# A hybrid decoder block on eight cores: third x tile loaded later, two-part pooling, two-part last down tile

**Profiler page.** The page is one execution under the profiler, slowest core; times in us unless marked ns, Lnnn a source line. Parts: engine busy times, 40 slices in busy tenths (PEclk is TensorE's granted clock), DMA queues, the critical chain, the costliest instruction groups (busy, mean ns, idle before and its releaser), DMA issues.

```text
span 1029.9 us, 19582 instructions; the slowest of 8 cores (1021.1 to 1029.9 us)
## 1 busy us (share of the span) xinstructions
PE 972.8 (94%) x6912; PEld 645.9 (63%) x6912; DVE 673.1 (65%) x992; ACT 527.5 (51%) x969; POOL 89.7 (9%) x175
## 2 busy tenths in 40 slices
PE   2689999999999999999899999999999999999993
PEld 1456666666666666666566666666666666666661
DVE  4687354535755998994359775453575599899146
ACT  3453322235587887864445322223557788885131
POOL 3110211100101011001010010000010100000000
PEclk9789999999999999999899999999999999999997
DMA  9998699811764675318589929550186463331225
GB/s 226 170 171 140 96 173 157 131 20 22 110 116 59 110 115 86 57 29 161 128 134 222 221 39 164 87 83 1 22 121 105 70 109 52 56 58 30 43 41 123
DMA packets 29391, 104.44 MB, mean 101 GB/s; under 512 B 3312, under 2 KB 6512, under 8 KB 27760
## 3 DMA queue, kind: packets, MB, share of 16 engines
q0 software_dynamic: 24336, 86.06, 52.6%
q1 hardware_dynamic: 4960, 17.12, 6.5%
HBM read 176.57 MB, written 8.39 MB: 180 GB/s over the span
## 4 chain that ended last, share of the span: by engine, by line
PE 88%; DMA 4%; DVE 3%; issue 2%; ACT 1%; POOL 0%; DVEq 0%; ACTq 0%; SPq 0%; POOLq 0%
PE ps L347 75%; PE ps L415 13%; DMA ring<-w_ada 3%; DMA aS<-xT 1%; DVE aG L937 1%; DVE aT L898 1%; PE ps L355 1%; DVE aS L985 1%; ACT aH L595 0%; ACT L571 0%; DVE aS L974 0%; POOL aX L1216 0%; ACT aH L698 0%; ACT L617 0%; DVE aH L1076 0%
## 5 line engine op out<-in xcount | busy, mean ns | idle before, releaser
L347 PE MATMUL ps<-aH,ring 128*128 128x342 bf16 (+1 forms) x4416 | 660.4, 309 | 8.3 <-ACT aH L698 3.5
L347 PEld LDWEIGHTS ps<-aH,ring 128*128 128x128 bf16 x4416 | 428.6, 97 | 225.8 <-issue 9.0
L415 PE MATMUL ps<-aG,ring 128*128 128x342 bf16 (+1 forms) x1056 | 155.5, 309 | 0.0
L415 PEld LDWEIGHTS ps<-aG,ring 128*128 128x128 bf16 x1056 | 103.3, 98 | 51.1
L347 PE MATMUL ps<-aG,ring 128*128 128x342 bf16 x768 | 119.0, 307 | 2.8 <-ACT aS L617 2.3
L347 PEld LDWEIGHTS ps<-aG,ring 128*128 128x128 bf16 x768 | 74.0, 97 | 41.1 <-issue 4.1
L629 ACT ACTIVATE aS<-ps 128x342 f32<-128x342 f32 x156 | 62.4, 454 | 29.3 <-PE ps L347 29.1
L1107 DVE TENSOR_TENSOR aS<-ps,aS 128x342 f32<-128x342 f32 (+1 forms) x48 | 24.7, 515 | 53.9 <-PE ps L347 53.9
L937 DVE TENSOR_TENSOR aG<-aG 128x1040 f32<-128x1040 f32 (+3 forms) x40 | 49.5, 1237 | 14.1 <-ACT aG L600 11.6
L985 DVE TENSOR_TENSOR aS<-aS,aT 128x342 f32<-128x342 f32 (+1 forms) x96 | 48.2, 510 | 14.6 <-ACT aT L574 14.6
L617 ACT ACTIVATE aS<-ps 128x342 f32<-128x342 f32 x48 | 21.1, 458 | 68.5 <-PE ps L347 65.0
(11 more groups left out here) (88 smaller groups left out, 904.3 us busy)
## 6 DMA issues: line engine op xcount, KB each, us to landing
ring<-w_in POOLq DMA_DIRECT2D x48, 512.0 KB, 19.7
ring<-w_up POOLq DMA_DIRECT2D x44, 512.0 KB, 9.0
ring<-w_ada POOLq DMA_DIRECT2D x24, 512.0 KB, 21.6
ring<-w_down POOLq DMA_DIRECT2D x32, 352.0 KB, 5.1
yT<-aX SPq DMA_DIRECT2D x3, 1368.0 KB, 17.4
ring<-w_bout POOLq DMA_DIRECT2D x8, 512.0 KB, 10.8
ring<-w_o POOLq DMA_DIRECT2D x8, 512.0 KB, 7.8
aX<-xT POOLq DMA_DIRECT2D x2, 1368.0 KB, 15.3
```

Source lines behind the costliest of these rows:

```text
L347: m = e.matmul(ps[:, 0:cols], l, r, start=i == 0, stop=i == len(pairs) - 1)
L415: m = e.matmul(ps[:, 0:wide(n, XO)], wd(g, c, f), gb(f, n), start=f == 0, stop=f == NFF - 1)
```

**Timings so far.**

| | us |
|---|---|
| median of three runs | 1030.83 |
| the three runs | 1030.43, 1030.83, 1121.62 |
| the profiled execution | 1031.4 |
| its slowest core's span | 1029.9 |
| spans of all cores | 1021.1 to 1029.9 |
| PE busy | 972.8 |
| VectorE busy | 673.1 |
| ScalarE busy | 527.5 |

**Task.**

```python
mod = c @ w_ada + b_ada                       # six vectors: sh1, sc1, gt1, sh2, sc2, gt2
h = rmsnorm(x, g_pre_mix) * (1.0 + sc1) + sh1
u_pool, u_x, u_b, u_c, z_a, z_b = split(h @ w_in)
pg = causal_multiscale_pool(u_pool)           # means over 2, 4, 8, 16 tokens, by channel group, minus u_pool
y_a = einsum(pg, w_pool) * pool_scale
y_b = (u_b * causal_dwconv(u_c * u_x, conv_w, conv_b)) @ w_bout
merged = sigmoid(z_a) * y_a + sigmoid(z_b) * y_b
x = x + gt1 * rmsnorm(merged @ w_o, g_post_mix)
h = rmsnorm(x, g_pre_ffn) * (1.0 + sc2) + sh2
gate, val = split(causal_dwconv(h @ w_up, ffn_conv_w, ffn_conv_b))
x = x + gt2 * rmsnorm((gelu(gate) * val) @ w_down, g_post_ffn)
```

**Patch.** In the start, the third x tile is loaded after the first two P blocks instead of ahead of w_ada; the fourth P block comes ahead of w_ada 0 to 3. P is done for tiles 0 and 1 for all eight chunks, with tile 2's sum of squares in between, then for tile 2. All eight chunks of U are kept (`U0`), so ScalarE's reads wait for no pooling. Pooling of a chunk is in two parts, over tiles 0 and 1 (columns 0 to 699) and over tile 2 with 15 columns before it. The shifted h is made ahead of the pooling of chunks 4 to 7, and the last WP group and its merge move behind UX and UC of chunk 0.

At the change of groups x tile 1's sum moves from behind down (n 0, c 7) to behind down (n 1, c 4), with ScalarE's and VectorE's work on it, and the norms of the old tiles move to fit.

In the tail, only group 1: down goes by chunk for c = 0 to 2 alone, then by tile for c = 3 to 7, and the third tile is two parts of 171 columns, 3 and 4. Each part has its sum, its root and its norm; the norm is three operations over four chunks at a time (gate, root, add) instead of sixteen over one. Three stores replace eight.

```diff
+LO = (0, 357, 699, 699, 870)
+HI = (357, 699, 1041, 870, 1041)
+LAST = (0, 1, 3, 4)
...
-    plan += [(("P", 0, p), "w_in", p, 2048) for p in range(3)]
+    plan += [(("P", 0, p), "w_in", p, 2048) for p in range(4)]
     plan += [(("ada", j), "w_ada", j, 2048) for j in range(4)]
-    plan.append((("P", 0, 3), "w_in", 3, 2048))
...
+def whole(c, n):
+
+    return min(n, NTILE - 1) if c < 3 else n
...
+        U0 = [area(G, 4164 * c, NT) for c in range(NCH)]
+        P0 = [area(G, 33312 + 4164 * s, NT) for s in range(2)]
...
+            def down_last(g):
+                early = [(c, n) for c in range(3) for n in range(NTILE)][:8]
+                e.wait_ge(*GB.at(g, FS - 1))
+                for c, n in early:
+                    down(g, c, n, 0, FS)
+                e.wait_ge(*GB.at(g, NFF - 1))
+                for c, n in early:
+                    down(g, c, n, FS, NFF)
+                down(g, 2, 2)
+                for i, n in enumerate(LAST):
+                    for c in range(3, NCH):
+                        down(g, c, n)
+                        if i >= 1 and c == 4:
+                            ones(4, g, LAST[i - 1])
+                ones(4, g, LAST[-1])
...
-                ones(1, 0, n)
+            ones(1, 0, 0)
+            ones(1, 0, 1)
...
-                    for n in range(NTILE):
-                        e.wait_ge(*HPA.at(n))
-                        e.wait_ge(*HPD.at(n))
-                        proj("P", g, 0, n, 0)
-                        proj("P", g, 1, n, 0)
-                    for c in range(2, 6):
-                        for n in range(NTILE):
-                            proj("P", g, c, n, 0)
-                    for j in range(4):
-                        ada(j)
-                    for n in range(NTILE):
-                        proj("P", g, 6, n, 0)
-                        proj("P", g, 7, n, 0)
+                    for p in range(4):
+                        for n in range(2):
+                            if p == 0:
+                                e.wait_ge(*HPA.at(n))
+                                e.wait_ge(*HPD.at(n))
+                            proj("P", g, 2 * p, n, 0)
+                            proj("P", g, 2 * p + 1, n, 0)
+                        if p == 1:
+                            ones(1, 0, 2)
+                    e.wait_ge(*HPA.at(2))
+                    e.wait_ge(*HPD.at(2))
+                    for c in range(NCH):
+                        proj("P", g, c, 2, 0)
+                        if c == 4:
+                            for j in range(4):
+                                ada(j)
...
-                        if c == 0 and g > 0:
+                        if c == 0:
                             wp(g, 3)
...
-                        if n == 0 and c == 7 and g + 1 < NG:
+                        if n == 1 and c == 4:
                             ones(1, g + 1, 1)
-                        if n >= 1 and c == 3 + n:
+                        if n >= 1 and c == 5:
                             ones(4, g, n - 1)
-                        if n == 2 and c == 6 and g + 1 < NG:
+                        if n == 2 and c == 6:
...
+                    for p in range(4):
+                        for n in range(2):
+                            u_evac(g, 2 * p, n)
+                            if (p, n) == (1, 0):
+                                squares1(0, 2)
+                            u_evac(g, 2 * p + 1, n)
+                        if p == 1:
+                            rs(1, 0, 2, RS0[2])
+                        if p == 2:
+                            plain(2)
+                    for c in range(5):
+                        u_evac(g, c, 2)
                     e.wait_ge(*DERS.at(0))
+                    shifted(0)
+                    u_evac(g, 5, 2)
+                    shifted(1)
+                    u_evac(g, 6, 2)
+                    u_evac(g, 7, 2)
+                    shifted(2)
...
+            def window_part(c, k):
+                p, s = c // 2, c % 2
+                w = 2 ** (p + 1)
+                b, hi = (0, TB[2]) if k == 0 else (TB[2] + 1 - 16, NT)
+                src, out = U0[c], pg(0, c)
+                e.wait_ge(*UE.at("p", 0, c, 1 + k))
+                for st in range(p + 1):
+                    dst = P0[taken[0] % 2]
+                    taken[0] += 1
+                    sh = 2 ** st
+                    lo = b + 2 * sh - 1
+                    e.tensor_tensor(dst[:, lo:hi], src[:, lo:hi], src[:, lo - sh:hi - sh],
+                                    ALU.add).then_inc(*PL.on(0, c, k, st))
+                    e.wait_ge(*PL.at(0, c, k, st))
+                    src = dst
+                if k == 1:
+                    e.scalar_tensor_tensor(out[:, TB[2] - XM:NM], src[:, TB[2]:NT], 1.0 / w, U0[c][:, TB[2]:NT],
+                                           ALU.mult, ALU.subtract).then_inc(*PGR.on(0, c))
+                    return
+                if c >= 6:
+                    e.wait_ge(*FULL.at("wp", 0, 1, NTILE - 1))
+                e.tensor_tensor(TC[s][:, :], src[:, XM:XM + CW], TAB[:, (1 + p) * CW:(2 + p) * CW],
+                                ALU.mult).then_inc(*PL.on(0, c, "few"))
+                e.scalar_tensor_tensor(out[:, CW:TB[2] - XM], src[:, XM + CW:TB[2]], 1.0 / w,
+                                       U0[c][:, XM + CW:TB[2]], ALU.mult, ALU.subtract)
+                e.wait_ge(*PL.at(0, c, "few"))
+                e.tensor_tensor(out[:, 0:CW], TC[s][:, :], U0[c][:, XM:XM + CW], ALU.subtract)
...
+            def gate_last(g, n):
+                e.wait_ge(*SQA.at(4, g, n))
+                e.wait_ge(*SQD.at(4, g, n))
+                for c in range(NCH):
+                    e.wait_ge(*of_dn(g, c, whole(c, n)).at("dn", g, c, whole(c, n)))
+                w = HI[n] - LO[n]
+                for k in range(2):
+                    o = four(OF[:, :], k, LO[n] - XO, HI[n] - XO)
+                    gate = DER[:, 24 + 4 * k:28 + 4 * k].rearrange("p (c o) -> p c o", o=1).to_broadcast([128, 4, w])
+                    e.tensor_tensor(o, o, gate, ALU.mult).then_inc(*ON.on(4, g, n, k, "gate"))
+            def norm_last(g, n, rst):
+                w = HI[n] - LO[n]
+                root = rst[:, 0:w].rearrange("p (o t) -> p o t", o=1).to_broadcast([128, 4, w])
+                e.wait_ge(*RSY.at(4, g, n))
+                for k in range(2):
+                    o = four(OF[:, :], k, LO[n] - XO, HI[n] - XO)
+                    e.wait_ge(*ON.at(4, g, n, k, "gate"))
+                    e.tensor_tensor(o, o, root, ALU.mult).then_inc(*ON.on(4, g, n, k))
+                for k in range(2):
+                    o = four(OF[:, :], k, LO[n] - XO, HI[n] - XO)
+                    x = four(X[:, NCH * TB[2]:NCH * TB[3]], k, LO[n] - TB[2], HI[n] - TB[2])
+                    e.wait_ge(*ON.at(4, g, n, k))
+                    e.tensor_tensor(x, o, x, ALU.add).then_inc(*XR.on(4, g, n, 4 * k + 3))
+            def norms_last(g):
+                for c in range(3):
+                    for n in range(NTILE):
+                        evac4(g, c, n)
+                for i, n in enumerate(LAST):
+                    for c in range(3, NCH):
+                        evac4(g, c, n)
+                        if i == 1 and c == 4:
+                            postnorm4(g, 0)
+                        if i == 2 and c == 4:
+                            postnorm4(g, 1, 0, 5)
+                        if i == 3 and c == 4:
+                            gate_last(g, 3)
+                            norm_last(g, 3, RSB[0])
+                    square4(g, n, LAST[i - 1])
+                    if i == 2:
+                        postnorm4(g, 1, 5, NCH + 1)
+                gate_last(g, 4)
+                norm_last(g, 4, RSB[1])
...
+                    window_part(0, 0)
+                    square1(0, 2)
+                    window_part(1, 0)
+                    norm_first(2)
+                    e.wait_ge(*XN.at(1, 0, 2, NCH - 1))
+                    plain(2)
+                    window_part(2, 0)
+                    window_part(3, 0)
+                    window_part(0, 1)
+                    window_part(1, 1)
                     for j in range(4):
                         ada(j)
                     e.wait_ge(*CT.at("ada", 3))
                     e.tensor_copy(CTF[:, 0:1], MOD[:, 0:1]).then_inc(*DERS.on(0))
+                    shifted(0)
+                    mask(1)
+                    shifted(1)
+                    shifted(2)
+                    window_part(4, 0)
+                    window_part(2, 1)
+                    window_part(3, 1)
+                    merge_a(g, 0)
+                    window_part(5, 0)
+                    window_part(4, 1)
+                    window_part(5, 1)
+                    merge_a(g, 1)
+                    window_part(6, 0)
+                    merge_a(g, 2)
+                    ada(8)
+                    ada(9)
+                    window_part(7, 0)
+                    window_part(6, 1)
```

(46 more changed lines are left out.)

197 lines of the change are left out of this document (88 added, 109 removed).

**After the run.** Faster: a run takes 1.3% less time than it did.

The changed kernel takes 0.9866 of the time of the kernel before, 95% interval 0.9842 to 0.9889; its profiled execution took 1017.11 us against 1031.4. The forecast was 1017.1 us, in a range of 1012.0 to 1025.0. (The median of its five runs, 1085.04 us, can't be set beside the 1030.83 of before: in most of them one die's cores were held at a lower clock.) Measured once more later, in another comparison, the same kernel took 1018.83 us profiled, median 1019.14, ratio 0.9879 [0.9857, 0.9902]. So the gain is 12.5 to 14 us, and the forecast lies at its far end: that it met the first measurement to 0.1 us is luck.

The account below looks back on a forecast made before the run. The prediction took TensorE, busy 94%, as the bound, with only its waits and half-clock stretches to win. Start −6.3, change of groups −5.4 and tail −2.0 summed to −13.7, giving 1017.1 us on the median, range 1012.0 to 1025.0.

Parts of the forecast that it names:

- Start: From the beginning to the block after UC of chunk 0: −6.3 us, bounds −10 and −2.
- The w_ada step: Start: with the third x tile no longer ahead of w_ada, PE starts P at 32.1, 4.4 us earlier.
- The wait of 3.4 and its cold restart: Start: PE's wait for the shifted h goes, −3.4 us, and the half clock after it, −3.0; 0.5 comes back.
- VectorE's chain: Start: VectorE's pooling and merges from 67.9 to 109.1 without a pause, 41.2 us, with merge waits of 2.0 and 0.8.
- Change of groups: Moving x tile 1's sum cuts PE's wait from 4.36 to 1.1 us and avoids half clock: −5.4, bounds −6 and −2.
- Tail: End of group 1: VectorE ends 4.0 us earlier, but stores limit the gain to −2.0 us.
- the stores' term: Tail: 1024 small pieces take 6.2 us by a line through whole rows and 1368 B pieces, landing at 1027.5.
- Rival 1: VectorE bounds the start: at 10% dearer, 4.1 us, the time is 1021.2; chance 0.17.
- Rival 2: Tail: small store pieces cost what larger ones do, 3.0 us more than taken, 1020.1; chance 0.13.
- Rival 3: Tail: last stores find a nearly empty queue and go by their bytes, −4.9 instead of −2.0, 1014.2; chance 0.1.
- Rival 4: Start: transfers are ordered otherwise and w_ada does not come 4.4 us earlier, 1021.5; chance 0.03.
- Rival 5: Start and change of groups: five waits each drop the clock, 3.0 us each, 1032.1; chance 0.03; the 2.0 alone 0.09.

Follow-up runs that it names:

- the tail alone: Kernel before with only group 1's last down tile in two parts and three stores; ratio 0.9979 [0.9969, 0.999], 1029.21 us profiled.
- the added pass: Changed kernel with one more pooling pass of 1040 columns, result unused, on VectorE ahead of the second merge; 1020.53 us in one profiled execution.
- the doubled pieces: Changed kernel with its two last stores each cut in two by columns, 2048 pieces of 340 and 344 bytes; 1023.72 us in one profiled execution.
- whole rows: Changed kernel with the third tile stored at the very end in two stores of 5472-byte pieces instead of three stores; ratio 0.9834, 1015.41 us profiled.
- the third tile put back: Changed kernel with the third x tile issued right behind the second, ahead of w_ada; 1021.97 us in one profiled execution.
- the version with both edits: Changed kernel with last stores in 5472-byte pieces and VectorE's merges ahead of first pooling parts; ratio 0.983, 1013.27 us profiled.

**Why the prediction was right, and where not.**

The time was right, by steps of which most were right and some made up for each other; that the sum came so close is luck, as the tail shows.

- **Start, −6.3 predicted, −6.1 measured.** The w_ada step held: the third tile ahead of it is worth 4.4 predicted and 4.9 when put back. In the trace the last w_ada block came 3.6 us earlier and P 4.0, where 4.4 was said: P began at 32.51 instead of 32.1. The third sum cost 1.2 on the path as said. The wait of 3.4 and its cold restart went; 0.40 came back, 0.5 was said. VectorE's chain ran from 68.56 to 109.0, 40.4 us against 41.2, and the two waits for merges were 1.61 and 0.49 against 2.0 and 0.8. That this chain sets the two waits is shown by the pass added to it.
- **Change of groups, −5.4 predicted, −5.2 measured.** The size was right, one number in it not: the first wait was 1.82, not 1.1. Between the runs it was 1.02 to 1.97, since the x tile's landing moves by that much against PE, and each time the sum behind it took 1.32 us, its time at full clock. The second wait was 1.37 as of old, where 1.4 to 1.8 was said; the five steps of the old norm did not come in its way.
- **Tail, −2.0 predicted, −3.1 measured, and −0.9 when the kernel was measured again.** The step that missed is the stores' term. I priced 1024 pieces of 684 bytes at 6.2 us by a line through whole rows and 1368-byte pieces. The bytes moved for 5.5 us in the first measurement and 6.4 in the second, so the price lay between. But I took the landing behind them as fixed, and it is not: from the last bytes to the end of the span it was 1.7 us before (1028.2 to 1029.9), 1.7 in the first measurement and 3.0 in the second, and the same kernel ended 7.5 and 9.6 us behind VectorE on its slowest cores. The −2.0 lies between the two, as the tail alone (−1.9) does. VectorE's own part was −4.4, where −4.0 was said.
- **Rival 1** (VectorE 10% dearer) fell: it was 2% cheaper. Its mechanism is real, as the added pass shows.
- **Rival 2** (small pieces cost like larger ones) fell by the price in the first trace: 5.9 ns a piece where 1368-byte pieces take 7.6 ns (181 GB/s in the earlier trace rows). In the second measurement a piece took 6.8 ns, half way from the 6.1 of the forecast to the 7.6 of this rival.
- **Rival 3** (last stores by bytes) fell by the doubled pieces. The Trainium skill's fit (DMA: Bandwidth & Descriptors, anatomy of one DMA), about 2.0 us plus bytes over 436 GB/s, gives an estimated 3.6 us for a store of 684 KB and 2.8 for one of 342 KB. That fit is for transfers that GpSimd issues, and these are issued by SP. Here the whole rows took 3.7, with which it agrees, and the 342 KB in small pieces a median of 6.3 and 8.6, with which it does not. The same page names 512 bytes as the least for full rate (Specifications); the trace disagrees, as 684-byte pieces moved 115 GB/s where 5472-byte ones moved 383.
- **Rival 4** (transfers in another order) fell by the third tile put back.
- **Rival 5** (a clock drop at each new wait) fell: behind every new wait the clock was 1.00, and it was so in all runs, with waits of up to 1.97 us (whole rows). It came true at 3.10, with the added pass.

What stays open: what a wait between 1.97 and 3.10 us would cost, as no run has one inside the work; and why small stores end up to 2 us apart, by chance or by the chip. To settle the second, the same kernel would have to run again on the first chip.

**What to carry to other kernels.**

Follow the one queue in order and ask what stands ahead of the block that the first large stage needs: a tile that is wanted 20 us later costs its whole transfer there. When the last tile is cut to shorten the chain before the end, count the pieces of its stores and not only the bytes: here whole rows issued later end sooner than halves issued early. And a wait under 2 us cost this kernel its own length, while waits of 3.10 and 3.43 us cost 1.7 and 3.0 us more for the clock: here, short waits in the place of a long one gained more than the difference of their lengths.

**What the runs showed of the hardware.**

Time for one piece of a store to HBM, from the rate of its window: 6.2 ns at 340 to 344 bytes (55 GB/s), 5.9 at 684 (115) and 6.8 in the second measurement (100), 7.6 at 1368 (181), 14.3 at 5472 (383). Half of 684 bytes made a piece cheaper by no more than the two measurements at 684 differ.

PE's first stretch of P, 64 matmuls after a wait of 3.1 us, took 10.97 to 12.61 us between the runs of kernels with the same start. The granted clock reads 1.00 all through it in the trace of the version with both edits, but the counts don't agree with that:

```profile
37.00:38.00 1.00, 1.00 (x5) 0.55 (x4) 0.00 (x0) 0.37 (x1) 0.00 (x0) 1.00 0.92 184
...
39.00:40.00 1.00, 1.00 (x9) 0.67 (x7) 0.14 (x1) 0.46 (x1) 0.00 (x0) 1.00 0.96 164
```

Five matmuls touch the first of these microseconds and nine the second. The rows say the same without counting edges: the 64 matmuls of the first stretch took 12.54 us, 0.196 each, and the next 104 took 15.51, 0.149 each. The 3.0 us too many are, by an estimate from these two rows, some 6 us at half rate, until about 38 or 39 us. Early in a trace, read the clock from the durations, and compare two starts from a row behind this stretch.
